# Reordering the start of a conditioned decoder layer: when x, the edge columns, the position weights and the first conditioning products are handled

### What does this kernel compute?

```
for each of 2 sequences, 8192 positions, D = 2048 (DEPTH = 1):
  shift1, scale1, gate1, shift2, scale2, gate2 = split(silu(c) @ w_ada + b_ada, 6)     # c: one vector per sequence
  h    = rms_norm(x, norm1_g) * (1 + scale1) + shift1
  proj = h @ w_in + b_in                      # 2048 -> 1024 a_val | 1024 a_gate | 1024 u | 1024 v | 4096 gates
  a    = a_val * sigmoid(a_gate)
  y_a  = silu(layer_norm(causal_dwconv31(a))) @ w_conv_out
  u, v = split(gelu(s_in)); v = layer_norm(v)
  v    = (w_spatial * causal_mask) applied to each chunk of 128 positions, per head group, + b_spatial
  y_b  = (u * v) @ w_sgu_out
  x    = x + gate1 * ((sigmoid(g_a) * y_a + sigmoid(g_b) * y_b) @ w_out)
  h    = rms_norm(x, norm2_g) * (1 + scale2) + shift2
  val, gt = split(causal_dwconv3(h @ w_up))   # 2048 -> 2 x 5632
  x    = x + gate2 * ((silu(gt) * val) @ w_down)
return rms_norm(x, final_g)
```

### What was edited?

- SyncE issues the 16 transfers of x first. The edge columns, the identity, the mask, the position weights and their bias, and `bvbc` are issued once the last conditioning pair has been multiplied.
- TensorE multiplies conditioning pairs 0 to 3 behind the squares of blocks 1, 5, 9 and 13; the other twelve follow the sums, with up to two `first_glu` steps behind each.
- The weights of the second GLU gate column are fetched ahead of conditioning pair 15.
- Masking the position weights, summing them, and squaring, summing and normalising the edge columns move behind the first GLU columns. The squares of the edge columns go through `hx`.

```diff
+EARLY = 4
...
-    bank_at.add(("wsum", 0))
-    bank_at.add(("wsum", 1))
-    for i in range(4):
+    for i in range(3):
         bank_at.keep(("n1", 0, i), False)
     sq_keys += [("n1", 0, k) for k in range(KC)]
-    for i in range(4):
+    for i in range(3):
         bank_at.release(("n1", 0, i))
     bank_at.next = 0
     for k in range(KC):
+        if k == KC - 1:
+            slot_at.add(("gate", 0, 1))
...
+                bank_at.add(("wsum", 0))
+                bank_at.add(("wsum", 1))
+                bank_at.add(("n1", 0, 3))
...
-        sqb = [sb(f"sq{i}", [128, W + 128], BF16) for i in range(NSQ)]
+        sqb = [sb(f"sq{i}", [128, W], BF16) for i in range(NSQ)]
...
-        maskT, idf = tmps[0][:, 0:128], tmps[1][:, 0:128]
+        idf, maskT = A[:, 16896:17024], A[:, 17024:17152]
...
+            def ada_pair(k):
+                out = take("ada0", k)
+                for c, m in ((0, 16 + k), (1, k)):
+                    loaded("ada", m)
+                    wv = slot128("ada", m)
+                    ins = group(out[:, c:c + 1], [(wv[:, kk, :], csb[:, kk:kk + 1]) for kk in range(KC)])
+                ins.then_inc(full("ada0", k)[0], 1)
+
             w.wait_ge(S["const"], 1)
-            for half in range(2):
-                w.wait_ge(S["wsb"], 4 * half + 4)
-                for gg in range(4):
-                    ins = group(bank("wsum", half)[:, gg * 128:(gg + 1) * 128], [(ones1[:], wsb[:, half * 4 + gg, :])])
-                ins.then_inc(full("wsum", half)[0], 1)
             for k in range(KC):
                 w.wait_ge(S["sq"], sq_done("n1", 0, k))
                 buf = sqbuf("n1", 0, k)
                 for i, (c0, c1) in enumerate(GLU_TILES[0]):
-                    e.matmul(bank("n1", 0, i)[:, 0:c1 - c0], lhsT=onesD[:], rhs=buf[:, c0:c1], start=(k == 0), stop=(k == KC - 1))
-                ins = e.matmul(bank("n1", 0, 3)[:, 0:128], lhsT=onesD[:], rhs=buf[:, W:W + 128], start=(k == 0), stop=(k == KC - 1))
+                    ins = e.matmul(bank("n1", 0, i)[:, 0:c1 - c0], lhsT=onesD[:], rhs=buf[:, c0:c1], start=(k == 0), stop=(k == KC - 1))
                 ins.then_inc(S["sq_read"], 1)
-            w.wait_ge(S["csb"], 1)
+                if k % (KC // EARLY) == 1:
+                    w.wait_ge(S["csb"], 1)
+                    ada_pair(k // (KC // EARLY))
...
-            for k in range(KC):
-                out = take("ada0", k)
-                for c, m in ((0, 16 + k), (1, k)):
-                    loaded("ada", m)
-                    wv = slot128("ada", m)
-                    ins = group(out[:, c:c + 1], [(wv[:, kk, :], csb[:, kk:kk + 1]) for kk in range(KC)])
-                ins.then_inc(full("ada0", k)[0], 1)
-                if k:
-                    first_glu(k - 1)
+            done = 0
+            for k in range(EARLY, KC):
+                ada_pair(k)
+                while done < min(k, 2 * (k - EARLY) + 1):
+                    first_glu(done)
+                    done += 1
             first_glu(KC - 1)
...
+                    if (s, j) == (0, 1):
+                        for half in range(2):
+                            out = take("wsum", half)
+                            w.wait_ge(S["wsb"], 4 * half + 4)
+                            for gg in range(4):
+                                ins = group(out[:, gg * 128:(gg + 1) * 128], [(ones1[:], wsb[:, half * 4 + gg, :])])
+                            ins.then_inc(full("wsum", half)[0], 1)
+                        out = take("n1", 0, 3)
+                        ins = group(out[:, 0:128], [(onesD[:], hx[:, k, :]) for k in range(KC)], lambda k: (S["xesq"], k + 1))
+                        ins.then_inc(full("n1", 0, 3)[0], 1)
...
-                if k == 0:
-                    w.wait_ge(S["xe_in"], 16)
                 w.wait_ge(S[f"x_in{k}"], 16)
                 buf = sq_for("n1", 0, k)
-                e.activation(out=buf[:, W:W + 128], in_=xe[:, k, :], func=AF.Square)
                 e.activation(out=buf[:, 0:W], in_=X[:, k, :], func=AF.Square).then_inc(S["sq"], 1)
...
-            root("n1", 0, 3, long0[:, W:W + 128], 128)
...
+                    if (s, j) == (0, 0):
+                        w.wait_ge(S["xe_in"], 16)
+                        for k in range(KC):
+                            e.activation(out=hx[:, k, :], in_=xe[:, k, :], func=AF.Square).then_inc(S["xesq"], 1)
+                    if (s, j) == (0, 1):
+                        root("n1", 0, 3, long0[:, W:W + 128], 128)
+                    if (s, j) == (0, 3):
+                        for k in range(KC):
+                            w.wait_ge(S["xen"], k + 1)
+                            e.activation(out=hx[:, k, :], in_=xe[:, k, :], func=AF.Identity, bias=MOD(k),
+                                         scale=G1P(k)).then_inc(S["hx"], 1)
...
-            w.wait_ge(S["c_id"], 16)
-            e.tensor_copy(out=identb[:], in_=idf).then_inc(S["ident"], 1)
             w.wait_ge(S["c_vecs"], 16)
-            w.wait_ge(S["c_mask"], 16)
-            w.wait_ge(S["c_wsp"], 16)
-            for g in range(CC):
-                e.tensor_tensor(out=wsb[:, g, :], in0=wspf[:, g * 128:(g + 1) * 128], in1=maskT, op=ALU.mult).then_inc(S["wsb"], 1)
...
-            w.wait_ge(S["c_bsp"], 16)
-            w.wait_ge(S["const"], 1)
-            for half in range(2):
-                w.wait_ge(*full("wsum", half))
-                for gg in range(4):
-                    g = half * 4 + gg
-                    e.scalar_tensor_tensor(out=bfull[:, g, :], in0=bank("wsum", half)[:, gg * 128:(gg + 1) * 128], scalar=V("slb", g),
-                                           in1=bspf[:, g * 128:(g + 1) * 128], op0=ALU.mult, op1=ALU.add).then_inc(S["bfull"], 1)
-            for i, (c0, c1) in enumerate(GLU_TILES[0]):
-                flip("n1", 0, i, long0[:, c0:c1])
-            flip("n1", 0, 3, long0[:, W:W + 128])
...
+            def position_weights():
+                w.wait_ge(S["c_id"], 16)
+                e.tensor_copy(out=identb[:], in_=idf).then_inc(S["ident"], 1)
+                w.wait_ge(S["c_mask"], 16)
+                w.wait_ge(S["c_wsp"], 16)
+                for g in range(CC):
+                    e.tensor_tensor(out=wsb[:, g, :], in0=wspf[:, g * 128:(g + 1) * 128], in1=maskT, op=ALU.mult).then_inc(S["wsb"], 1)
+
+            def position_bias():
+                w.wait_ge(S["c_bsp"], 16)
+                for half in range(2):
+                    w.wait_ge(*full("wsum", half))
+                    for gg in range(4):
+                        g = half * 4 + gg
+                        e.scalar_tensor_tensor(out=bfull[:, g, :], in0=bank("wsum", half)[:, gg * 128:(gg + 1) * 128], scalar=V("slb", g),
+                                               in1=bspf[:, g * 128:(g + 1) * 128], op0=ALU.mult, op1=ALU.add).then_inc(S["bfull"], 1)
+
+            def edge_norm():
+                flip("n1", 0, 3, long0[:, W:W + 128])
+                for k in range(KC):
+                    e.tensor_tensor(out=xe[:, k, :], in0=xe[:, k, :], in1=long0[:, W:W + 128], op=ALU.mult).then_inc(S["xen"], 1)
+
             w.wait_ge(S["bada1"], 1)
-            done = 0
+            for k in range(EARLY):
+                mod0(k)
+            for i, (c0, c1) in enumerate(GLU_TILES[0]):
+                flip("n1", 0, i, long0[:, c0:c1])
+            w.wait_ge(S["sq"], KC)
+            done = EARLY
             for k in range(KC):
-                w.wait_ge(S["sq"], KC)
                 e.tensor_tensor(out=X[:, k, :], in0=X[:, k, :], in1=long0[:, 0:W], op=ALU.mult).then_inc(S["xn"], 1)
-                if k % 2 == 1:
+                if k >= 5 and k % 3 == 2:
                     mod0(done)
                     done += 1
-            for k in range(KC):
-                e.tensor_tensor(out=xe[:, k, :], in0=xe[:, k, :], in1=long0[:, W:W + 128], op=ALU.mult).then_inc(S["xen"], 1)
-                if k % 2 == 1:
-                    mod0(done)
-                    done += 1
+            while done < KC:
+                mod0(done)
+                done += 1
...
+                    if (s, j) == (0, 0):
+                        position_weights()
+                    if (s, j) == (0, 1):
+                        position_bias()
+                        edge_norm()
...
+                if k == KC - 1:
+                    load(("gate", 0, 1), w_in_d[9])
                 load(("ada", 16 + k), w_ada_d[16 + k])
                 load(("ada", k), w_ada_d[k])
...
-            e.dma_start(out=xe[:, :, :], in_=xd[:, :, 0:HALO]).then_inc(S["xe_in"], 16)
             for k in range(KC):
                 e.dma_start(out=X[:, k, :], in_=xd[:, k, HALO - HB:HALO + T]).then_inc(S[f"x_in{k}"], 16)
-                if k == 0:
-                    e.dma_start(out=maskT, in_=mask_d).then_inc(S["c_mask"], 16)
-                    e.dma_start(out=wspf, in_=wsp_d).then_inc(S["c_wsp"], 16)
-                    e.dma_start(out=bspf, in_=bsp_d).then_inc(S["c_bsp"], 16)
```

(38 more changed lines are left out.)

### What does the profiler show before the change?

One profiled execution on the slowest core, in us unless ns is written; L12 is line 12 of the kernel. 1 busy time (PEld: TensorE's weight loads), 2 busy tenths in 40 slices (PEclk: granted clock), 3 DMA queues, 4 the chain that ended last, 5 costly groups with the idle time before them and its releaser, 6 DMA issues.

```text
span 3738.5 us, 57466 instructions; the slowest of 8 cores (3719.6 to 3738.5 us)
## 1 busy us (share of the span) xinstructions
PE 3552.4 (95%) x22088; PEld 2042.5 (55%) x22088; DVE 1504.5 (40%) x2595; ACT 956.6 (26%) x1603; POOL 329.8 (9%) x628
## 2 busy tenths in 40 slices
PE   3599899999999999999999999999999999999997
PEld 1266466666566564655644444444446566565663
DVE  2113452222454353544553344111255445354455
ACT  3212321111342130332341232111143123031232
POOL 0100100100011001011010000000000000001000
PEclk8599999999999999999999999999999999999998
DMA  8954665556475445446477214545634444444434
GB/s 196 149 87 74 105 110 102 100 104 152 75 119 100 82 74 83 75 98 135 76 145 152 63 23 91 84 70 83 141 51 80 72 81 67 81 84 70 84 64 118
DMA packets 106874, 355.31 MB, mean 95 GB/s; under 512 B 11632, under 2 KB 13936, under 8 KB 106608
## 3 DMA queue, kind: packets, MB, share of 16 engines
q0 software_dynamic: 89856, 306.22, 47.3%
q1 hardware_dynamic: 16752, 45.42, 3.5%
HBM read 624.23 MB, written 16.78 MB: 171 GB/s over the span
## 4 chain that ended last, share of the span: by engine, by line
PE 91%; DMA 4%; DVE 2%; ACT 1%; SPq 1%; issue 1%; DVEq 0%; POOL 0%; ACTq 0%; POOLq 0%
PE bank L532 90%; DMA slot<-w_ada 2%; SPq L1326 1%; ACT h L855 1%; DVE long L939 1%; PE bank L547 1%; DMA A<-xT 1%; DMA slot<-w_v 1%; DMA slot<-w_in 0%; PE bank L620 0%; DVE A L1254 0%; DMA slot<-w_up 0%; PE bank L733 0%; PE bank L660 0%; DVE A L1225 0%
## 5 line engine op out<-in xcount | busy, mean ns | idle before, releaser
L532 PE MATMUL bank<-h,slot 128*128 128x344 bf16 (+4 forms) x12832 | 2033.5, 319 | 17.0 <-DMA slot<-w_in 10.4
L532 PEld LDWEIGHTS bank<-h,slot 128*128 128x128 bf16 x12832 | 1247.3, 97 | 772.8 <-issue 26.5
L532 PE MATMUL bank<-B,slot 128*128 128x512 bf16 (+1 forms) x4096 | 857.7, 366 | 0.0
L1208 DVE SCALAR_TENSOR_TENSOR tmp<-bank,vecs_s,tmp 128x342 f32<-128x342 f32 (+1 forms) x1056 | 555.9, 569 | 552.9 <-ACT tmp L891 552.4
L532 PEld LDWEIGHTS bank<-B,slot 128*128 128x128 bf16 x4096 | 400.2, 98 | 429.4 <-issue 3.2
L891 ACT ACTIVATE tmp<-bank,vecs_s 128x342 f32<-128x342 f32 (+1 forms) x528 | 336.4, 638 | 1125.6 <-PE bank L532 1124.0
L1225 DVE SCALAR_TENSOR_TENSOR A<-bank,dv,A 128x512 f32<-128x512 f32 x256 | 192.2, 751 | 388.3 <-PE bank L532 387.9
L532 PE MATMUL bank<-A,slot 128*128 128x342 bf16 (+1 forms) x1280 | 235.0, 336 | 0.5 <-DVE A L1128 0.5
L1144 DVE TENSOR_TENSOR tmp<-tmp,bank 128x342 f32<-128x342 f32 (+1 forms) x80 | 46.6, 582 | 445.0 <-PE bank L532 442.4
L532 PE MATMUL bank<-B 128*128 128x342 bf16 (+1 forms) x1240 | 217.0, 336 | 0.0
L1264 POOL DMA_DIRECT2D slot<-w_up x176 | 93.0, 529 | 1045.2 <-PE bank L532 1038.5
(11 more groups left out here) (111 smaller groups left out, 1401.6 us busy)
## 6 DMA issues: line engine op xcount, KB each, us to landing
slot<-w_up POOLq DMA_DIRECT2D x176, 512.0 KB, 6.4
slot<-w_in POOLq DMA_DIRECT2D x112, 512.0 KB, 6.4
slot<-w_ada POOLq DMA_DIRECT2D x96, 512.0 KB, 7.5
slot<-w_dn POOLq DMA_DIRECT2D x128, 352.0 KB, 4.9
slot<-w_cs POOLq DMA_DIRECT2D x32, 512.0 KB, 7.0
slot<-w_out POOLq DMA_DIRECT2D x32, 512.0 KB, 6.3
slot<-xT POOLq DMA_DIRECT2D x32, 512.0 KB, 5.0
A<-xT SPq DMA_DIRECT2D x16, 528.0 KB, 19.3
```

The lines of the kernel that those rows point to most:

```text
L532: last = e.matmul(out, lhsT=l, rhs=r, start=(i == 0), stop=(i == len(pairs) - 1))
L1208: e.scalar_tensor_tensor(out=t_, in0=bank("up", s, q, f, i, half)[:, tap:tap + n], scalar=V("fdw", jj * 3 + tap), in1=t_, op0=ALU.mult, op ...
```

### How long did it take before?

| | before |
|---|---|
| time, median of 3 (lowest to highest) | 3740.06 us (3736.52 to 4388.22) |
| profiled execution: time, span of its slowest core (core 3) | 3740.05 us, 3738.5 us |
| spans of the eight cores | 3719.6 to 3738.5 us |
| TensorE busy | 3552.4 us, 95% of the span |
| VectorE, ScalarE, GpSimd busy | 1504.5, 956.6, 329.8 us |
| mean granted TensorE clock | 0.974 to 0.980 |
| TensorE busy in the page's first two slices of 40 (93.5 us each) | tenths 3 and 5; nearly all later slices 9 |

### What did the forecast say?

The prediction took the DMA engines, not TensorE, to bound the kernel up to about 176 us. Gains of 9, 6 and 4 us, together 19, less 2 and 1 us, gave net 16 us: 3723 us, range 3711 to 3734 us.

### What happened to the run time?

New time over old: 0.9961, so close to no change.

| | before | after |
|---|---|---|
| median time | 3738.2 us | 3723.8 us |
| ratio, 95% interval | | 0.9961, 0.9951 to 0.9972 |
| profiled execution: span of its slowest core | 3738.5 us | 3723.4 us |
| spans of the cores | 3719.6 to 3738.5 us | 3706.0 to 3723.4 us |
| start of the first convolution eviction, mean of the cores | 279.7 us | 266.1 us |

What follows compares the result with a forecast made beforehand.

Steps and rivals of the forecast that it cites:

- The start is bound by the DMA engines, and what it wins comes off the end whole.: Up to about 176 us DMA engines bound, not TensorE; after that TensorE is nearly always busy, so time won stays whole.
- 2.75 MB less ahead of the last pair give 9 us.: Ahead of the last conditioning pair: taking out edge columns, mask, weights, biases and identity, 2.75 MB, wins 9 us.
- Eight more loads, asked for during the sums, fill about 6 of the 7.6 us that the DMA engines idle at 60 to 80 us.: At 60 to 80 us: fetching weights during the sums saves no bytes but fills about 6 of 7.6 us idle.
- The wait of 7.2 us for the second GLU column goes, at the price of 3.3 us ahead of the last pair: 4 us net.: At the second GLU column: its 7.2 us weight wait goes, its load ahead of pair 15 costs 3.3 us; 4 us net.
- The moved transfers stall TensorE by some 2 us, the moved sums cost 1 us.: After two GLU columns: the moved 2.75 MB compete with GLU weights, 2 us of stalls; moved sums cost about 1 us.
- The strongest way to slower: Behind pair 15: edge columns again take 30.7 us, TensorE stands some 16 us, delayed GLU weights add 10: 3748 us.
- forecast sum of 16 us: Whole kernel: gains together 19 us, less 2 us of stalls and about 1 us of moved sums; net 16 us or a little more.

### Why was the prediction right in its sum but not in all its terms?

The kernel got faster by 14.4 us, 3738.2 to 3723.8 us; 3723 us was forecast, in a range of 3711 to 3734 us. **The main cause is DMA time taken out from ahead of the conditioning weights.** With the transfers of the edge columns, mask, identity and position weights put back among those of x, and all else of the change kept, the kernel took 3733.0 us, and the first convolution started 9.7 us later, of the 13.6 us that the change wins there. The second cause is one load: with nothing but the second gate column's weights fetched ahead of the last conditioning pair, the kernel before won 3.6 us at that point. The rest of the change, early pairs and moved work, has 13.6 - 9.7 - 3.6 = 0.3 us. These three add up because they are one way from before to after: first the load, then the early pairs and the moved work, last the transfers. In another order the shares differ: without the load, all the rest of the change won 279.7 - 274.4 = 5.3 us, and the load on top of it 8.2 us. So the two causes are worth more together than apart. The moved work was not run alone.

- *The start is bound by the DMA engines, and what it wins comes off the end whole.* Right: 13.6 us at the first convolution, 14.4 us at the end.
- *2.75 MB less ahead of the last pair give 9 us.* Right with the load ahead in place: 9.7 us. The price came from the engine time per byte of the queue that carries x, 39.6 us for 11.84 MB in the kernel before.
- *Eight more loads, asked for during the sums, fill about 6 of the 7.6 us that the DMA engines idle at 60 to 80 us.* Wrong, and the step that failed. They were 0.62 busy there before and 0.60 after. With all pairs put back behind the sums the kernel took 3724.7 us, ratio 0.9965 against the change's 0.9961, and the first convolution started 1.4 us later; the early pairs alone, in the kernel before, gave a ratio of 1.0001. Up to the sums the DMA engines are full, so each weight load that comes sooner holds x back: x landed at 74.4 us with early pairs and at 58.8 us without. The fourth pair stands in TensorE's program behind the square of block 13, and its two slots come free only then, at 77 to 78 us. By that time x has landed and the slots are full, so the DMA engines have nothing to do: they are 0.24 and 0.01 busy (72 to 76 and 76 to 80 us). So the hole came back, later.
- *The wait of 7.2 us for the second GLU column goes, at the price of 3.3 us ahead of the last pair: 4 us net.* The size was right when done alone, 3.6 us, but by luck. The wait was that of the slowest core; on the mean of the eight cores it was 6.0 us. The last pair came 3.4 us later, and TensorE got a new wait of 1.0 us for ScalarE: 6.0 - 3.4 - 1.0 = 1.6 us. The other 2 us are a term that the prediction did not have: behind the gap the next column ran 86 matmuls in its first 15 us at a granted clock of 0.84, without the gap 92 at 0.97, in spite of the wait for ScalarE. Taken out of the full change the load cost 8.2 us. There the gap was 9.9 us on the mean of the cores, since the load met the edge transfers (it took 9.9 us instead of 7.2 us to land on the slowest core), and the wait for ScalarE does not arise. 9.9 - 6.0 = 3.9 us and 1.0 us are about the difference of 8.2 - 3.6 = 4.6 us. There too the gap cost a slower next column, 17.19 us instead of 15.12 us for 96 matmuls.
- *The moved transfers stall TensorE by some 2 us, the moved sums cost 1 us.* The sums took 1.3 us. The stalls did not come: the edge columns landed in 8.5 us, and TensorE had 15 us of the second column to do.
- *The strongest way to slower: the edge columns take 30.7 us again, and TensorE stands 16 us.* It did not happen. The 30.7 us were the price of a place at the start, where x and seven weight loads came at once: put back there, in the kernel after, the edge columns took 30.7 us again. Behind the last pair a few weight loads are all they share with.

That the forecast sum of 16 us was near the measured 14.4 us is in part luck: of the 6 us for the early pairs next to nothing came, and no stall (2 us), 0.7 us more from the bytes and the faster column behind the closed gap partly made up for it.

The Trainium skill, DMA: Bandwidth & Descriptors, section "Queues, rings and completion order", says that each engine goes round between the queues that have work, packet by packet. The traces agree in that the queues share the engines, though no view here shows single packets: with early pairs the median transfer of x took 41.8 us to land, with all pairs behind the sums 32.3 us, and the total that the engines moved by 60 us stayed nearly the same (216 and 213 GB/s with and without early pairs).

### What carries over to other kernels?

Where the DMA engines are full, ask what bytes the next stage does not need and send them behind it: that is time won, at the rate the queues show. Pulling a needed load ahead of another needed load wins only idle time of the engines, and only if the slot it wants is freed before that idle time starts; look in the trace at when it is freed, not at how many loads could be asked for. Look as well at which slot a load takes its turn in: one seat earlier can be the difference between a prefetch and a full latency.

### What did the runs show that was not expected?

The granted clock in the profile can read 1.00 while the array is at half speed. In the run with all pairs behind the sums, core 7 reads 1.00 from 60 to 160 us; in the kernel before, core 3 reads 0.50 from 80 to 160 us. But their matmuls of the first GLU column take the same time. The groups by shape, 0 to 158 us of the former, and 0 to 175 us of the latter:

```profile
L580 PE MATMUL bank<-h,slot 128*128 128x352 bf16 x84 | 26.9, 493 | 12.3 <-ACT h L789 12.3
```

```profile
L573 PE MATMUL bank<-h,slot 128*128 128x352 bf16 x96 | 30.7, 493 | 13.8 <-ACT h L778 13.8
```

493 ns both, where in the kernel before the matmuls of the same shape behind that column, up to 220 us, take 323 ns in the mean. Their pace is the same too: the six matmuls of one step span 1.92 us in both runs, but only 1.06 us where the kernel after does them at full speed (at 102.8 us on core 1). So a mean clock of 0.990 on that core, against 0.974 to 0.980 before, is no faster clock. The Trainium skill, TensorE: Matmul & The Clock Gate, section "Seeing it yourself", warns that the clock events in a trace "have been observed to be unreliable"; this run agrees. The duration of a matmul of known shape is the better witness.
